# Eleven fetched rows of a 128-expert lookup: multiplied on GpSimd and summed on ScalarE during the top-k

## The edit

Rows 0 to 10 are no longer VectorE's. During the top-k GpSimd multiplies each of them with the tokens, between the low halves of three slabs and the next three, and ScalarE sums the product with an accumulating copy, behind every third hidden tile from the 18th on. GpSimd fetches the row that takes the place of the one before when ScalarE has summed that. VectorE starts with row 11, once ScalarE's sums are there; 96 rows go to the one-hot steps and 12 to the last tiles, as before, and the 9 that are left go to the first four groups (2, 2, 2, 3). GpSimd takes 14 instead of 16 low halves before it waits for the row numbers. ScalarE's loop over tiles of one block of the top-k is written out.

```diff
 ROW_STEPS = TD // BATCH
-ROWS_IN_TAIL, ROWS_FIRST = 12, 5
+ROWS_BEFORE, ROWS_IN_TAIL, ROWS_GROUPS = 11, 12, 4
+LOWS_FIRST = 14
...
-    at_step = [[2 * x, 2 * x + 1] for x in range(ROW_STEPS)]
-    tail = list(range(2 * ROW_STEPS, 2 * ROW_STEPS + ROWS_IN_TAIL))
-    rest = list(range(2 * ROW_STEPS + ROWS_IN_TAIL, SLOTS))
-    u_at = {g: rest[ROWS_FIRST * g:ROWS_FIRST * g + ROWS_FIRST] for g in range(len(rest) // ROWS_FIRST)}
+    at_step = [[ROWS_BEFORE + 2 * x, ROWS_BEFORE + 2 * x + 1] for x in range(ROW_STEPS)]
+    done = ROWS_BEFORE + 2 * ROW_STEPS
+    tail = list(range(done, done + ROWS_IN_TAIL))
+    rest = list(range(done + ROWS_IN_TAIL, SLOTS))
+    u_at = {g: rest[len(rest) * g // ROWS_GROUPS:len(rest) * (g + 1) // ROWS_GROUPS] for g in range(ROWS_GROUPS)}
...
-            split_slabs(U_AT, 16)
+            split_slabs(U_AT, LOWS_FIRST)
             pool.wait_ge(r_ix, 1)
             pool.wait_ge(r_kept, 16)
             for s in range(U_RING):
                 fetch_u(s)
-            split_slabs(U_AT + 16, AHEAD * TT - 16)
-            for s in range(U_RING, SLOTS):
+            pool.wait_ge(p_tc, 1)
+            for s in range(ROWS_BEFORE):
+                for n in range(3):
+                    split_slab(U_AT + LOWS_FIRST + 3 * s + n)
+                row = u_row[s % U_RING]
+                pool.wait_ge(r_l[s % U_RING], 16 * (s // U_RING + 1))
+                pool.tensor_tensor(row, row, xt, ALU.mult).then_inc(r_mul, 1)
+                if s:
+                    fetch_u(s - 1 + U_RING)
+            for u in range(LOWS_FIRST + 3 * ROWS_BEFORE, AHEAD * TT):
+                split_slab(U_AT + u)
+            for s in range(ROWS_BEFORE - 1 + U_RING, SLOTS):
                 fetch_u(s)
...
+            def sum_row(s):
+                row = u_row[s % U_RING]
+                act.wait_ge(r_mul, s + 1)
+                act.activation(row, row, ACT.Copy, accum_out=row_hid[:, s:s + 1]).then_inc(r_use, 1)
+
+            def sums_behind(u):
+                n = u - LOWS_FIRST - 3
+                if n >= 0 and n % 3 == 0 and n // 3 < ROWS_BEFORE:
+                    sum_row(n // 3)
+
             for q in range(TT):
-                if q == 0:
-                    for u in range(4 * TURNS):
-                        ahead_gelu(u)
-                else:
-                    with act.Fori(0, TURNS) as i:
-                        for r in range(4):
-                            ahead_gelu(AHEAD * q + r, i)
+                for u in range(AHEAD * q, AHEAD * q + 4 * TURNS):
+                    ahead_gelu(u)
+                    sums_behind(u)
                 gate_exp(q)
                 if q < TT - 1:
                     for r in range(4 * TURNS, AHEAD):
                         ahead_gelu(AHEAD * q + r)
+                        sums_behind(AHEAD * q + r)
                     if q:
                         take_slots(q - 1)
             for u in range(AHEAD * (TT - 1) + 4 * TURNS, AHEAD * TT - 1):
                 ahead_gelu(u, high=u < AHEAD * TT - 2)
+                sums_behind(u)
             take_slots(GT - 1)
             ahead_high(AHEAD * TT - 2)
             ahead_gelu(AHEAD * TT - 1)
+            sums_behind(AHEAD * TT - 1)
...
-                if s == 0:
+                if s == ROWS_BEFORE:
                     dve.wait_ge(p_tc, 1)
+                    dve.wait_ge(r_use, ROWS_BEFORE)
                 dve.scalar_tensor_tensor(row, row, 1.0, xt, ALU.mult, ALU.mult, accum_out=row_hid[:, s:s + 1]).then_inc(r_use, 1)
```

More of the change, by code:

```diff
@@ L697, in build @@
         r_use = sem("row_used")
+        r_mul = sem("row_multiplied")
         p_w = sem("expert_weights_ready")
```

## The computation

```python
def one_block(xb):                                   # 128 tokens
    q = jnp.einsum('nd,dc->nc', xb, w_query).reshape(PEER_BLOCK, PEER_HEADS, 2, PEER_QUERY_DIM // 2)
    s = jnp.einsum('nhpc,hpkc->nhpk', q, subkeys).astype(jnp.float32)
    sv, si = lax.top_k(s, PEER_TOPK)
    cand_s = (sv[:, :, 0, :, None] + sv[:, :, 1, None, :]).reshape(PEER_BLOCK, PEER_HEADS, PEER_TOPK * PEER_TOPK)
    cand_i = (si[:, :, 0, :, None] * N_KEYS + si[:, :, 1, None, :]).reshape(PEER_BLOCK, PEER_HEADS, PEER_TOPK * PEER_TOPK)
    top_s, pos = lax.top_k(cand_s, PEER_TOPK)
    experts = jnp.take_along_axis(cand_i, pos, axis=-1).reshape(PEER_BLOCK, PEER_HEADS * PEER_TOPK)
    gates = jax.nn.softmax(top_s, axis=-1).reshape(PEER_BLOCK, PEER_HEADS * PEER_TOPK)
    u = u_table[experts]
    hid = jax.nn.gelu(jnp.einsum('nkd,nd->nk', u, xb).astype(jnp.float32), approximate=False) * gates
    return jnp.einsum('nk,nkd->nd', hid.astype(xb.dtype), v_table[experts])
```

## The kernel as it stood

| | |
|---|---|
| time, median of 3 runs | 3135.95 us (3134.98 to 3136.44) |
| the profiled execution | 3134.24 us, its span 3132.4 us |
| TensorE busy (matmul) | 3071.9 us, 98% |
| VectorE, ScalarE, GpSimd busy | 2073.1 us (66%), 1167.4 us (37%), 771.8 us (25%) |
| row multiplied and summed on VectorE (L2847) | 128 times, 151.7 us, 1220 ns each |
| low half of a slab on GpSimd (L921) | 167 times, 413.8 us, 2484 ns each |
| issue of a row's fetch on GpSimd (L934) | 128 times, 1262 ns each |
| granted TensorE clock, mean | 0.995 |

### Profiler output for the unedited kernel

How to read it: one execution, slowest core, us unless ns; L and a number is a source line. 1 busy time by engine, 2 the same in 40 slices (tenths; PEclk the granted TensorE clock), 3 DMA queues, 4 the chain that set the end, 5 groups by cost and what they waited for, 6 DMA issues and landing times.

```text
span 3132.4 us, 44263 instructions
## 1 busy us (share of the span) xinstructions
PE 3071.9 (98%) x16765; PEld 2715.0 (87%) x16765; DVE 2073.1 (66%) x3537; ACT 1167.4 (37%) x1668; POOL 771.8 (25%) x431
## 2 busy tenths in 40 slices
PE   8999999999999899999999999999999999999998
PEld 7788899999999799999998888888887877788887
DVE  6685459998999688888867665544445354436663
ACT  4444334345555333333333323323224344423222
POOL 2302436533333234344410001000003421141000
PEclk9999999999999999999999999999999999999999
DMA  5201346579999999999923323333323311133322
GB/s 168 82 28 55 95 134 201 159 231 348 346 352 345 381 342 394 382 374 373 381 101 100 95 88 101 95 99 94 99 89 98 94 48 41 48 92 92 99 87 94
DMA packets 187934, 542.24 MB, mean 173 GB/s; under 512 B 17680, under 2 KB 77328, under 8 KB 187152
## 3 DMA queue, kind: packets, MB, share of 16 engines
q1 hardware_dynamic: 131536, 378.29, 36.4%
q0 software_dynamic: 36864, 134.23, 11.4%
q10 hardware_dynamic: 19392, 27.83, 2.6%
HBM read 483.62 MB, written 54.39 MB: 172 GB/s over the span
## 4 chain that ended last, share of the span: by engine, by line
PE 85%; DVE 10%; DMA 3%; ACT 1%; issue 1%; SPq 0%; DVEq 0%; ACTq 0%
PE ring_banks L300 23%; PE ring_banks L302 22%; PE ring_banks L301 22%; PE work_banks L300 3%; PE work_banks L301 3%; PE work_banks L302 3%; PE work_banks L1451 2%; PE ring_banks L1613 1%; DMA slot<-u 1%; DMA u_row<-u_rows,row_numbers 1%; PE work_banks L1582 1%; DVE vlo L2907 1%; PE work_banks L1585 1%; PE ring_banks L1287 1%; DVE hot L2823 1%
## 5 line engine op out<-in xcount | busy, mean ns | idle before, releaser
L300 PE MATMUL ring_banks<-xx,wlo 128*128 128x512 f32 (+2 forms) x2704 | 1000.7, 370 | 9.5 <-DVE wlo L2303 7.2
L302 PE MATMUL ring_banks<-xx,whi 128*128 128x512 f32 (+2 forms) x2704 | 991.9, 367 | 0.0
L301 PE MATMUL ring_banks<-xx,whi 128*128 128x512 f32 (+2 forms) x2256 | 820.8, 364 | 0.0
L1725 ACT ACTIVATE whi<-slot 128x1024 fp32r<-128x1024 f32 x427 | 451.6, 1059 | 903.6 <-DMA slot<-w 573.7
L921 POOL TENSOR_TENSOR wlo<-slot,whi 128x1024 fp32r<-128x1024 f32 x167 | 413.8, 2484 | 1381.0 <-ACT whi L1725 1380.8
L300 PEld LDWEIGHTS ring_banks<-xx,wlo 128*128 128x128 f32 x2704 | 510.0, 189 | 74.4 <-DVE wlo L2303 7.5
L302 PEld LDWEIGHTS ring_banks<-xx,whi 128*128 128x128 f32 x2704 | 509.7, 188 | 63.4
L301 PEld LDWEIGHTS ring_banks<-xx,whi 128*128 128x128 f32 x2256 | 425.7, 189 | 46.7 <-issue 0.2
L2303 DVE TENSOR_TENSOR wlo<-slot,whi 128x1024 fp32r<-128x1024 f32 x260 | 317.1, 1223 | 185.9 <-ACT whi L1725 175.8
L2098 ACT ACTIVATE vhi<-v 128x1024 fp32r<-128x1024 f32 x128 | 135.6, 1062 | 317.5 <-DMA v<-v 316.7
L943 POOL DMA_INDIRECT v_row<-v,row_numbers x128 | 189.4, 1479 | 254.8 <-DVE row_sum L2857 206.4
(11 more groups left out here) (512 smaller groups left out, 4963.8 us busy)
## 6 DMA issues: line engine op xcount, KB each, us to landing
slot<-w SPq DMA_DIRECT2D x301, 512.0 KB, 3.6
slot<-u SPq DMA_DIRECT2D x128, 512.0 KB, 5.1
v<-v SPq DMA_DIRECT2D x128, 512.0 KB, 8.1
early<-early ACTq DMA_DIRECT2D x128, 192.0 KB, 5.5
ge<-early SPq DMA_DIRECT2D x32, 768.0 KB, 14.0
gates<-stage SPq DMA_DIRECT2D x47, 512.0 KB, 9.3
gbuf<-gates SPq DMA_DIRECT2D x31, 768.0 KB, 7.9
hT<-xT SPq DMA_DIRECT2D x8, 256.0 KB, 6.5
```

Of the source, the lines that this page charges most:

```text
L300: pe.matmul(out, w[1], x[0], start=start, stop=False)
L301: pe.matmul(out, w[0], x[1], start=False, stop=False)
L302: return pe.matmul(out, w[0], x[0], start=False, stop=stop)
L1725: act.activation(whi[s % RING], slot[s % RING], ACT.Copy).then_inc(whr, 1)
```

## A guess before measuring

In the top-k VectorE and TensorE nearly set the pace together; after the hidden tiles TensorE waits for VectorE. From 3136 us, 10 gained at the end and 5 lost gave 3131 us, range 3121 to 3142.

## On the chip

The edit cost 0.65% of the run time.

The changed kernel takes 3154.8 us (median of 6 runs, 3148.59 to 3160.65) against 3136.19 us: the ratio is 1.0065, with a 95% interval of 1.0055 to 1.0076. It is slower by about 0.65%, 18.6 us. The profiled execution has a span of 3152.0 us, 19.6 us more than the one before.

The account below looks back on a forecast made before the run.

Parts of the forecast that it names:

- 5 lost in the top-k: Top-k: collisions on VectorE and low halves delayed behind ScalarE's sums were counted as 5 us lost in all.
- the way it named for the other side: Fetches slow slab loads, TensorE stalls 2 us at each of eleven rows, plus collisions: 20 us lost, 3146 us; slower 0.20.
- The gain at the end: After the hidden tiles, 9 rows instead of 20 in four groups: about 8 of TensorE's 9.5 us waits back.
- 2 us of clock: After the hidden tiles: about 2 us more gained from a clock that sags less after the gaps.
- some eight more such collisions: Top-k: GpSimd's eleven added multiplications, about 2.5 us each, hold VectorE some eight more times, costing 2 to 6 us.
- The mechanism: Top-k: the same VectorE operation on "hot" takes 3.32 us in one place and 1.24 in another while GpSimd works.
- The delay of the low halves: Top-k: GpSimd waits for ScalarE's sum before splitting on; up to 1 us every third tile, mostly hidden by 7 us idle.

## Review

### Why the prediction was wrong

The prediction was 3131 us, 10 us gained at the end and 5 lost in the top-k; measured are 3154.8 us against 3136.2. Even the way it named for the other side, 3146 us, fell short.

**The gain at the end came, but smaller.** The prediction said that 9 instead of 20 rows of VectorE in the first four V groups give back about 8 of 9.5 us of TensorE's waits and 2 us of clock. Through the V groups the changed kernel took 4.0 us less than before, and six experimental variants of it 5.8 to 9.0 us less. Of the 9.5 us, 2.7 stood ahead of the first row of these groups and stayed. Of the rest a wait remained that the rows had hidden: VectorE, ready earlier for the second V group, stood 7.5 us for the load of that group's hidden values, and TensorE 2.2 us behind it. The clock gave nothing back that the traces show: over 70 us from the first V product on the granted clock was 0.95 before and 0.95 in the changed kernel. Another 2.8 us came from the last tiles, where VectorE's twelve rows stayed as they were; that part is not what the prediction argued, and its cause stays open.

**The failing step is the price of the products in the top-k: "some eight more such collisions cost 2 to 6 us".** The top-k took 241.8 us instead of 224.4, so 17.4 us more. The main cause is that GpSimd's eleven products hold up VectorE, which paces the top-k. With the products taken out, and the fetches, sums and waits left in, the top-k took 230.9 us and the kernel 3140.7; with the products left in and seven fetches and GpSimd's wait for the latest sum taken out, 243.3 us and 3154.9. The work on VectorE is the same in all of them: its search operations have 139.5 to 141.8 us in the top-k in every run, its other operations 106.5 us before, 124.7 in the changed kernel, 125.9 with the products alone and 104.1 without them. So 26 us of products on GpSimd go with about 18 us of holds on VectorE, an engine with no slack.

The mechanism was read rightly, one operation at 1.24 us and at 3.32 us, but its price does not follow from these rows: the difference is 2.1 us, and eight of them are 16.6 us, not 2 to 6. Nothing in the prediction says what would hide the rest; VectorE's slack in that stretch was about 1 us of 50, so the holds went into the time. The trace before could also have priced the products by their amount: VectorE's operations in the top-k are 50 us longer in all than the shortest of their forms, beside 120 us of low halves on GpSimd, a share of 0.42, which for eleven products of 2.5 us gives an estimate of 11 us. In all eight traces, of the kernel before, the changed one and its six variants, that share of GpSimd's low halves and products lies between 0.40 and 0.51. The number of held operations, of which the prediction spoke, did not rise in the changed kernel (25 before, 23 after, by at least 0.4 us each); the holds were longer, 68 us in all. With the products alone it did rise, to 35.

**A wait that the prediction did not price.** The diff makes VectorE wait for all eleven sums before its first own row, and ScalarE's last sum stands behind the last of the 48 tiles. VectorE waited 6.6 us there, and TensorE 6.0 us for the first one-hots behind it. With that sum alone put earlier the wait is gone, the one-hot steps went from 374.8 back to 369.0 us (369.3 before), and the kernel took 3148.5 us: 6 us.

**The delay of the low halves was about right, and mostly hidden.** The prediction counted up to 1 us of TensorE's time every third tile, because GpSimd waits for a sum before it splits on, and said that idle time hides most of it. TensorE waited 10.9 us in seven places, 1.8 at most. In the changed kernel VectorE is later still: with the fetch issued a round later TensorE no longer waited for a low half, and the kernel took 3156.3 us. Without the products, with 12.7 us of such waits, the top-k was still 6.5 us longer than before.

**The long holds are not the main cost.** Three operations of VectorE took 9.8 to 9.9 us, and they looked like the whole answer. Without the fetches of seven rows no operation on the tile "hot", where these three stood, was longer than 3.31 us, and the kernel still took 3152.2 us: the same GpSimd work then held more operations, 32 instead of 23, once each.

The sum from the runs: 17.4 us for the top-k and 5.5 for the one-hot steps, less 6.8 at the end, is 16.1 of the 19.6 us between the two profiled executions. The other 3.5 us come before the top-k, in a stretch that the change does not touch: from 240 to 300 us TensorE's granted clock was 0.94 in the changed kernel and 1.00 before. All seven traces of the changed kernel and its variants reach the first score matmul 2 to 5 us later than the one trace of before. Whether that is the change's doing was not tried and stays open.

With the eleven rows left out altogether the kernel took 3133.1 us (ratio 0.9983 to 1.0002). That is the gain at the end less the wait for the count of the sums, which copies kept up in this kernel; so even free products would have won little without moving that last sum.

### What to carry to other kernels

Work moved to GpSimd beside a chain of short operations on VectorE is not free because GpSimd is idle there: price it by the holds on VectorE, here about 18 us for 26 us of products, and only then ask whether VectorE has that slack. The trace before gives a first price, how long VectorE's operations are already held by the work that GpSimd does there. Look for the form that is slow in some places and fast in others (min, median and max of one line), see what the other engine does at those places, and multiply the difference by the number of places that you expect. A count that must be complete before the next stage starts is a wait to be priced by where its last part stands in its engine's program.

### What the runs showed of the hardware

VectorE's operations with two inputs are held while a GpSimd operation on two SBUF tensors runs, mostly by up to that operation's 2.4 us, as one on "hot" takes 1.22 or 3.3 us. So are casts (0.22 or 2.4 us for one form) and operations with one input and a scalar (0.23 or 2.4 us). The search operations with one input are not (17.5 us for 64 before, 17.4 after). The Trainium skill's page "SBUF — State Buffer", section "Who interferes with whom", says that a VectorE instruction with two SBUF inputs contends with a GpSimd instruction that reads SBUF, and that one with at most one such input does not contend outside the 2-port modes. On the same page of the Trainium skill, the section "Summary: rules for kernel authors" says that the second one to issue blocks until the first finishes. The traces agree with both for the operations with two inputs and for the search, with these numbers; in which mode the held operations with one input ran no trace shows.

Not expected were holds over several GpSimd operations, and here the measurement goes beyond "until the first finishes". Some operations of VectorE that began in the last part of a fetch's issue on GpSimd were held to the end of the whole run behind it: 9.8 us behind three low halves and a product, 7.6 behind a product and two low halves, 7.8 behind three low halves alone. Others that began in the middle of a run behind a fetch were held over two operations (4.5 us with the products taken out, 5.2 with the last sum put earlier). But a fetch in front does not always do it: in the changed kernel VectorE got in after each operation of two such runs of four (from 587.6 and from 649.0 us on, four operations held by 2.1 us each). Where no fetch stood in front, with seven of the fetches taken out, no operation on "hot" was longer than 3.43 us. What decides between the two stays open.
